# Two-layer decoder trunk on one core: the low-part products of the second layer's feature units at the end, VectorE's post-processing ahead of the next low part, and the parameter loads one place earlier

## The chip, the core and the metric

One core of a Trainium2 chip runs the whole program. Its engines work side by side, each through its own queue in order: TensorE (PE) multiplies, VectorE (DVE), ScalarE (ACT) and GpSimd (POOL) do the elementwise work, and SyncE (SP) issues the DMAs. They wait for each other through semaphores. The metric is the device time of one execution in microseconds, the median of several runs. The kernel before takes 1326.18 us (three runs, 1325.89 to 1326.19).

## What is computed

A causal decoder trunk of two layers on 512 tokens of 1024 features, all float32. In layer 0 a normed input is projected, goes through an mLSTM of four heads and a differential attention of four heads, and is projected back; then a SwiGLU FFN of 2816. Layer 1 is what the change touches:

```python
y = rmsnorm(h, g)
q, k_c, v_c, k_s, v_s, k_w, v_w, gate_pre = split_cols(y @ w_in, ODD_SPLITS)   # 1024, six of 256, 48
q_rot = partial_rope(q, pos)                       # 16 heads of 64, the first 16 features turned
kc = silu(blocks(k_c + pos_k) @ w1_k) @ w2_k       # 31 blocks of 32 tokens; the same for vc
k_s, k_w = partial_rope(k_s, pos), partial_rope(k_w, pos)
out = g0 * attend(q, kc, vc) + g1 * attend(q_rot, top-6 blocks of k_s, v_s) + g2 * attend(q_rot, window of k_w, v_w)
h = h + out @ w_out;  h = h + swiglu_ffn(h)
```

A last RMSNorm follows.

## The kernel before

**Products in three parts.** To keep float32 accuracy on the fast float32r path, each weight w is split in a high part wh = round(w) and a low part wl = w - wh, and so is y. A product is wh*yh + wh*yl + wl*yh, three matmuls for each of the eight slices k of the 1024 features (mm3, lines 734 to 736). The weights come in units: one unit is a 1024 x 128 tile of weights (512 KB). A unit goes through a raw buffer (four of them), its high part is made by ScalarE (split_high, L585, or in two halves L574 and L577), its low part by VectorE (split_low, L604, or in two halves L593 and L596); high and low parts have two buffers each, so the split of unit u + 2 can start only when TensorE is through with unit u (semaphore unit_done). Units in the list HALVED (KW1, Q1, Q2, Q3, Q5, Q6, Q7 in this stage) are split in halves: the first half may start when TensorE has finished half of unit u (semaphore half_read), the second at its end.

**Feature units.** feature_unit waits for the low part of its unit (split_low) and a free PSUM bank, and then issues 24 matmuls of 512 columns, for k = 0..7 the three products of slice k. hidden_unit (C1K and C1V, the first layer of the block compression) issues 12 matmuls of 256 columns and waits for the low part and for the entries cmp_low it reads.

**Order of the second layer's projection.** KC0, KC1, VC0, VC1, KS0, KS1, KW0, C1K0, KW1, Q0, C1K1, Q1, C1K2, Q2, C1K3, Q3, Q4, C1V0, Q5, C1V1, Q6, C1V2, Q7, GT, C1V3, VSW0 to 3. The order is written out by hand and each engine walks it. For each unit u

- ScalarE does split_high(u + 2), then post(u): high parts of the compression's input (cmp_high, L1574), copies of turned keys into both halves of the partitions (L1553), and behind Q4 the copies of the compressed keys (L1508, L1510);
- VectorE does split_low(u + 2), then post(u), which waits for unit_done(u). For keys (KS, KW) post scales the PSUM bank by the angles (L1931, L1932), shuffles (L1934) and subtracts (L1939). For queries it takes the bank (L1828), shuffles (L1903), multiplies (L1913, L1914) and adds (L1918). Between these lie two to four entries cmp_low(e) (L2092), each of which waits for ScalarE's cmp_high(e): KS0 three, KS1 two, KW0 four, KW1 two, Q0 four, Q1 to Q4 three each, Q5 and Q6 two, Q7 none;
- SP loads unit u + 4 into the raw buffer once split_low(u) is done.

**The start.** SP's queue issues in order: the identity, the first quarters of x and of the first weights, then for q = 1, 2, 3 a quarter of x and one unit of weights, then nine small DMAs of per-feature parameters (load_params), the constants, and the rest of the units. TensorE turns the parameters with one transpose (L881) between the products of the second and the third weight unit, ahead of the transposes (L841) of x quarter 3. ScalarE squares x rows (L1453) once all quarters are in.

Of the kernel before, what the change touches and what calls it, by code (L numbers as in the profile page):

```python
# [14 lines left out]
KT = D // P  # L15
# [15 lines left out]
RAW, SPL = 4, 2  # L31
# [51 lines left out]
def run(name, count, first=0):  # L83
    return [(name, first + j) for j in range(count)]
# [8 lines left out]
UNIT_LIST = (L0_UNITS + run("WO0", 8) + run("UP0", 2 * HT) + run("DN0", 16) + L1_UNITS  # L93
             + run("WO1", 8) + run("UP1", 2 * HT) + run("DN1", 16))
UNITS = len(UNIT_LIST)
AT = {unit: u for u, unit in enumerate(UNIT_LIST)}
FIRST = {name: AT[name, 0] for name, _ in UNIT_LIST}
HALVED = [u + 1 for u, (name, _) in enumerate(UNIT_LIST) if name in ("C1K", "C1V") and UNIT_LIST[u + 1][0] != "VSW"]
# [269 lines left out]
def trunk(nc, A, consts, out):  # L368
    with ExitStack() as ctx:
        at = [(nc.sbuf_base + 31) // 32 * 32]  # L370

        def place(name, width, dt=F32, offset=None):

            o = at[0] if offset is None else offset
            if offset is None:
                at[0] += (4 * width + 31) // 32 * 32
            return nc.alloc_sbuf_tensor_at(name, [P, width], dt, offset=o)[:, :]
# [3 lines left out]
        def S(name):  # L381
            if name not in sems:
                sems[name] = ctx.enter_context(nc.semaphore(name))
            return sems[name]
# [6 lines left out]
        yh = place("y_high", KT * T, F32R)  # L391
        yl = place("y_low", KT * T, F32R)
        rinv = place("rinv", T)
        raw = [place(f"raw{s}", UNIT) for s in range(RAW)]
        wh = [place(f"w_high{s}", UNIT, F32R) for s in range(SPL)]
        wl = [place(f"w_low{s}", UNIT, F32R) for s in range(SPL)]
# [128 lines left out]
        def ps(tile):  # L525
            b = BANK[tile][0]
            return abank[b] if b < ABANKS else aux[:, b - ABANKS, :]

        def col(m, n=P):
            return slice(m * n, (m + 1) * n)  # L530

        def tcol(m):
            return slice(m * T, (m + 1) * T)


        def bank_free(tile):
            return S(f"bank_free{BANK[tile][0]}")

        def wait_bank(eng, tile, it=0, per=0):

            n = BANK[tile][1]
            if n:
                eng.wait_ge(bank_free(tile), n + it * per)
# [97 lines left out]
        def _(sp):  # L641
# [4 lines left out]
            def load_features(q):  # L646
                sp.dma_start(x_tiles[:, :, col(q, 256)], x_dram[:, :, col(q, 256)]).then_inc(S(f"x_in{q}"), 16)

            def load_first():
                w = raw[0][:, 0:2 * T].rearrange("p (k n) -> p k n", n=T)  # L650
                for k, (x_in, w_in) in enumerate((("x_first", "w_first"), ("x_in0", "raw_in0"))):
                    sp.dma_start(x_tiles[:, :, col(k)], x_dram[:, :, col(k)]).then_inc(S(x_in), 16)
                    sp.dma_start(w[:, k, :], w_in0[:, k, 3080:3080 + T]).then_inc(S(w_in), 16)

            def load_params():
                for n, name in ((1, "l0_ffn_norm"), (2, "l1_mix_norm"), (3, "l1_ffn_norm"), (4, "final_norm")):
                    sp.dma_start(prow[8 * n:8 * n + 8, 0:P], A[name].rearrange("(m p) -> m p", p=P))\
                      .then_inc(S("params_in"), 16)
                sp.dma_start(prow[C_CONV:C_MLN, 0:P], A["l0_conv_w"].rearrange("j (m p) -> (j m) p", p=P))\
                  .then_inc(S("params_in"), 16)  # L660
                sp.dma_start(prow[C_MLN:C_DFN, 0:P], A["l0_mlstm_norm"]).then_inc(S("params_in"), 16)
                sp.dma_start(prow[C_DFN:C_POSK, 0:P], A["l0_diff_norm"]).then_inc(S("params_in"), 16)
                sp.dma_start(prow[C_POSK:C_POSV, 0:P], A["l1_cmp_pos_k"].rearrange("(c l) d -> c (l d)", l=2))\
                  .then_inc(S("params_in"), 16)
                sp.dma_start(prow[C_POSV:PROWS, 0:P], A["l1_cmp_pos_v"].rearrange("(c l) d -> c (l d)", l=2))\
                  .then_inc(S("params_in"), 16)

            def load_unit(u):
                name, j = stage_of(u)
                flat = raw[u % RAW]  # L670
                tile = flat[:, 0:KT * P].rearrange("p (k n) -> p k n", n=P)
                wide = flat[:, 0:KT * P].rearrange("p (k n) -> p k n", n=T)
                start = {"QK": 0, "O": 1536, "QD": 2056, "KD": 2568, "KC": 1024, "VC": 1280, "Q": 0, "KS": 1536,
                         "KW": 2048}
                if name in start:
                    w = w_in0 if u < len(L0_UNITS) else w_in1
                    load(sp, u, tile, w[:, :, start[name] + j * P:start[name] + (j + 1) * P])
                elif name in ("VM", "VD"):
                    c = 1024 if name == "VM" else 3080
                    load(sp, u, wide, w_in0[:, 2 * j:2 * j + 2, c:c + T])  # L680
                elif name == "VSW":
                    load(sp, u, wide[:, :, 0:256], w_in1[:, 2 * j:2 * j + 2, 1792:2048])
                    load(sp, u, wide[:, :, 256:512], w_in1[:, 2 * j:2 * j + 2, 2304:2560])
                elif name == "IF":
                    load(sp, u, flat[:, 0:KT * 8].rearrange("p (k n) -> p k n", n=8), w_in0[:, :, 2048:2056])
                elif name == "GT":
                    load(sp, u, flat[:, 0:KT * 48].rearrange("p (k n) -> p k n", n=48), w_in1[:, :, 2560:2608])
                elif name in w1:
                    load(sp, u, flat[:, 0:KT * P].rearrange("p (c n) -> p c n", n=256), w1[name][:, 4 * j:4 * j + 4, :])
                else:  # L690
                    load(sp, u, tile, w_out[int(name[2])][:, :, col(j)])
# [14 lines left out]

            load_first()
            for q in range(1, 4):
                load_features(q)
                load_unit(q)  # L710
            load_params()
            sp.dma_start(kc[:, P:K_END], consts[:, P:K_END]).then_inc(S("consts_in"), 16)
            for u in range(RAW, FIRST["UP0"]):
                load_unit(u)
# [16 lines left out]
        def _(pe):  # L731
            def mm3(o, ah, al, bh, bl, first, last):

                pe.matmul(o, ah, bh, start=first, stop=False)  # L734
                pe.matmul(o, ah, bl, start=False, stop=False)  # L735
                return pe.matmul(o, al, bh, start=False, stop=last)  # L736

            def unit_split(u, it=0, per=0):
                pe.wait_ge(S("split_low"), u + 1 + it * per)

            def feature_unit(u, tile, y_ready=None, it=0, per=0, uses=0, mid=None, source=None):

                s = u % SPL
                high, low = source or (yh, yl)
                unit_split(u, it, per)
                wait_bank(pe, tile, it, uses)
                for k in range(KT):
                    if y_ready:
                        pe.wait_ge(S(y_ready[0]), y_ready[1] + k)
                    mm = mm3(ps(tile)[:, :], wh[s][:, col(k)], wl[s][:, col(k)], high[:, tcol(k)], low[:, tcol(k)],  # L750
                             k == 0, k == KT - 1)
                    if mid is not None and k == 3:
                        mid()
                    if k == 3 and u + SPL in HALVED:
                        mm.then_inc(S("half_read"), 1)
                mm.then_inc(S("unit_done"), 1)
# [222 lines left out]
            for s in range(SLOTS):  # L979
                mid = last_spread if s == 0 else (lambda b=2 * s - 5: burst(b)) if s >= 3 else None  # L980
                feature_unit(SLOT0 + s, UNIT_LIST[SLOT0 + s], mid=mid)
                if s >= 2:
                    burst(2 * s - 4)
# [34 lines left out]
            def ffn(layer):  # L1018
                n = 1 + 2 * layer
                u0, up = FIRST[f"UP{layer}"], f"UP{layer}"  # L1020
                feature_unit(u0, (up, 0), ("y_low", 8 * n + 1))
                norm_columns(2 * layer + 1)
                feature_unit(u0 + 1, (up, 1))
# [91 lines left out]
            u = FIRST["KC"]  # L1115
# [47 lines left out]
            for hc in range(2):  # L1163
                mm = pe.matmul(ps(("KCD", 0))[:, 0:P], w2k[:, col(hc)], hid[:, col(hc)],
                               start=(hc == 0), stop=(hc == 1))
# [221 lines left out]
            u = FIRST["WO1"]  # L1387
# [412 lines left out]
        def _(dve):  # L1800
# [467 lines left out]
            for s in range(SLOTS):  # L2268
                u = SLOT0 + s
# [9 lines left out]
                elif name == "QK":  # L2279
                    q = s - 8  # L2280
# [38 lines left out]
                post(u)  # L2319
            ffn(0)  # L2320
            for u in range(FIRST["KC"], FIRST["WO1"]):
                if u < FIRST["WO1"] - 1:
                    split_low(dve, u + SPL)
                post(u)


            def gate_of(i, half, branch):
# [350 lines left out]
```

## Time and profile before

| | |
|---|---|
| median of the runs | 1326.18 us |
| the profiled execution's own time / its span | 1325.6 / 1323.7 us |
| TensorE busy | 99% |
| VectorE, ScalarE, GpSimd busy | 52%, 42%, 15% |
| TensorE's mean granted clock | 0.999 of full speed |
| chain of waits: TensorE, VectorE, ScalarE | 96%, 2%, 1% |
| weight units: issue to landing, median | 3.9 us for the input projection's |
| x quarters of 512 KB: issue to landing, median | 8.3 us |

Busy time is the time in which an engine has an instruction in flight; TensorE's matmuls overlap, so the distance between their starts tells more than their durations. The chain of waits follows the last instruction back through whatever released each step. The mean granted clock is the share of TensorE's full clock that the chip let through.

### The profile page before, as it was taken

The page shows a single profiled execution, that of the slowest core. Times are in us where ns is not written, and L with a number is a line of the kernel's source. Part 1 is how long each engine was busy: PE and PEld are TensorE (multiplying, and loading weights), DVE is VectorE, ACT ScalarE, POOL GpSimd, SP SyncE. Part 2 cuts the span into 40 slices and gives each one's busy share as a digit, 9 for nine tenths or more (in the row PEclk, how much of TensorE's full clock was granted, in tenths as well). Part 3 has the DMA queues.
Part 4 walks back from the last instruction along what each step waited for, and adds up shares of the span by engine and source line. Part 5 has one row for each costly group of instructions (what it writes and reads, how often), then busy time and mean ns, then how long its engine had stood idle before and what let it go on. Part 6 is the DMA issues. An engine that isn't in the chain of part 4 may idle for free.

```text
span 1323.7 us, 17963 instructions
## 1 busy us (share of the span) xinstructions
PE 1313.6 (99%) x6416; PEld 1050.4 (79%) x6416; DVE 692.0 (52%) x1292; ACT 554.7 (42%) x1008; POOL 199.5 (15%) x212
## 2 busy tenths in 40 slices
PE   9999999999999999999999999999999999999998
PEld 7777788888888888888788865568888888888887
DVE  5678886543333333232698778776433333333222
ACT  4436764433333333222274457785333333332222
POOL 2003571221111110100000002112211111110100
PEclk9999999999999999999999999999999999999999
DMA  8332222333333333332244310001333333333311
GB/s 250 82 80 65 65 65 64 96 96 95 95 95 95 95 107 112 106 87 79 80 127 120 95 33 17 1 1 33 98 93 95 96 97 99 100 116 102 104 48 64
DMA packets 206424, 114.11 MB, mean 86 GB/s; under 512 B 5760, under 2 KB 203648, under 8 KB 206240
## 3 DMA queue, kind: packets, MB, share of 16 engines
q1 hardware_dynamic: 205936, 113.03, 29.6%
q0 software_dynamic: 416, 0.35, 0.3%
q8 instruction: 33, 0.54, 0.2%
q14 instruction: 23, 0.19, 0.1%
q10 hardware_dynamic: 16, 0.00, 0.0%
HBM read 111.27 MB, written 2.10 MB: 86 GB/s over the span
## 4 chain that ended last, share of the span: by engine, by line
PE 96%; DVE 2%; issue 1%; ACT 1%; DMA 0%; POOL 0%; SPq 0%; POOLq 0%; DVEq 0%; ACTq 0%
PE acc L734 26%; PE acc L736 26%; PE acc L735 26%; PE acc L1312 3%; PE aux L1299 2%; PE aux L1219 2%; PE acc L1219 1%; PE aux L914 1%; PE acc L1299 1%; PE aux L924 1%; PE acc L1201 1%; PE aux L1180 1%; PE aux L933 0%; PE acc L856 0%; PE acc L865 0%
## 5 line engine op out<-in xcount | busy, mean ns | idle before, releaser
L604 DVE TENSOR_TENSOR w_low<-raw,w_high 128x1024 fp32r<-128x1024 f32 (+2 forms) x184 | 240.3, 1306 | 488.3 <-ACT w_high L585 488.2
L734 PE MATMUL acc<-y_high,w_high 128*128 128x512 f32 x992 | 392.1, 395 | 0.5 <-DVE w_low L596 0.3
L736 PE MATMUL acc<-y_high,w_low 128*128 128x512 f32 x992 | 386.6, 390 | 0.0
L735 PE MATMUL acc<-y_low,w_high 128*128 128x512 f32 x992 | 386.2, 389 | 0.0
L585 ACT ACTIVATE w_high<-raw 128x1024 fp32r<-128x1024 f32 (+2 forms) x185 | 205.0, 1108 | 302.3 <-PE acc L736 296.3
L734 PEld LDWEIGHTS acc<-y_high,w_high 128*128 128x128 f32 x992 | 185.8, 187 | 41.1 <-DVE w_low L596 1.7
L736 PEld LDWEIGHTS acc<-y_high,w_low 128*128 128x128 f32 x992 | 185.7, 187 | 39.9
L735 PEld LDWEIGHTS acc<-y_low,w_high 128*128 128x128 f32 x992 | 185.9, 187 | 38.8 <-issue 0.7
L734 PE MATMUL acc<-ffn_high,w_high 128*128 128x512 f32 (+1 forms) x374 | 141.0, 377 | 0.0
L736 PE MATMUL acc<-ffn_high,w_low 128*128 128x512 f32 (+1 forms) x374 | 140.8, 377 | 0.0
L735 PE MATMUL acc<-ffn_low,w_high 128*128 128x512 f32 (+1 forms) x374 | 140.8, 377 | 0.0
L2547 POOL TENSOR_TENSOR work<-work,work 128x512 f32<-128x512 f32 x44 | 56.9, 1293 | 417.7 <-DVE work L1828 417.7
L1588 ACT ACTIVATE ffn_high<-work 128x512 f32 (+1 forms) x44 | 27.9, 634 | 148.4 <-POOL work L2547 148.4
L734 PEld LDWEIGHTS acc<-ffn_high,w_high 128*128 128x128 f32 x374 | 70.4, 188 | 13.0
L736 PEld LDWEIGHTS acc<-ffn_high,w_low 128*128 128x128 f32 x374 | 70.4, 188 | 12.8
L735 PEld LDWEIGHTS acc<-ffn_low,w_high 128*128 128x128 f32 x374 | 70.4, 188 | 12.8
L1754 ACT ACTIVATE score<-score,neg_max 128x384 f32<-128x384 f32 (+3 forms) x128 | 68.8, 542 | 18.6 <-DVE neg_max L2411 18.5
L2533 POOL TENSOR_TENSOR work<-work,work 128x512 f32<-128x512 f32 x31 | 42.1, 1359 | 225.2 <-ACT work L1405 224.7
L1828 DVE TENSOR_TENSOR work<-acc,rinv 128x512 f32<-128x512 f32 x96 | 65.7, 684 | 12.7 <-ACT rinv L1409 7.2
L1583 ACT ACTIVATE work<-work 128x512 f32<-128x512 f32 x44 | 27.9, 634 | 80.3 <-DVE work L1828 80.3
L2641 POOL TENSOR_TENSOR o_rows<-o_rows,work 128x512 f32<-128x512 f32 x14 | 18.8, 1344 | 189.0 <-DVE work L2433 189.0
L1398 ACT ACTIVATE y_high<-residual,feature_params 128x512 fp32r<-128x512 f32 x31 | 22.1, 723 | 50.0 <-DVE residual L2042 32.0
(348 smaller groups left out, 1663.8 us busy)
## 6 DMA issues: line engine op xcount, KB each, us to landing
raw<-in_l_w_gate_dram SPq DMA_DIRECT2D x44, 512.0 KB, 3.8
raw<-in_l_w_up_dram SPq DMA_DIRECT2D x44, 512.0 KB, 3.8
raw<-in_l_w_down_dram SPq DMA_DIRECT2D x32, 704.0 KB, 4.5
raw<-in_l_w_in_dram SPq DMA_DIRECT2D x43, 512.0 KB, 3.9
raw<-in_l_w_out_dram SPq DMA_DIRECT2D x16, 512.0 KB, 3.6
raw<-in_l_w_in_dram SPq DMA_DIRECT2D x10, 256.0 KB, 3.0
raw<-in_l_cmp_w_k_dram SPq DMA_DIRECT2D x4, 512.0 KB, 3.8
raw<-in_l_cmp_w_v_dram SPq DMA_DIRECT2D x4, 512.0 KB, 3.8
```

The source lines that it names most:

```text
L585: act.activation(dst, src, ACT.Copy).then_inc(S("split_high"), 1)
L604: dve.tensor_tensor(dst, src, high.bitcast(F32), ALU.subtract).then_inc(S("split_low"), 1)
L734: pe.matmul(o, ah, bh, start=first, stop=False)
L735: pe.matmul(o, ah, bl, start=False, stop=False)
L736: return pe.matmul(o, al, bh, start=False, stop=last)
L1219: pe.matmul(scores_at(n), qrot[a, q], k, start=True, stop=True).then_inc(S("s_scores"), 1)
L1299: mm = pe.transpose(turn_bank(("probs", t))[:, col(q)], probs_at(n)[:, col(s)], ident)
L1312: mm = pe.matmul(ps(("OB", b))[64 * g:64 * g + 64, :].rearrange("p (h q) -> p h q", q=P), vsw[:, v:v + HD], probs[:, 4 * g:4 * g + 4, col(s)],
L1754: act.activation(probs_at(n), probs_at(n), ACT.Exp, scale=-1.0, bias=nmx[:, n % 16:n % 16 + 1], accum_out=rsum[:, n % 16:n % 16 + 1]).then ...
L1828: return dve.tensor_tensor(dst, ps(tile)[lo:hi, cols], rinv[lo:hi, cols], ALU.mult)
L2533: pool.tensor_tensor(tmp[0][:, 0:T], tmp[0][:, 0:T], tmp[1 + m % 2][:, 0:T], ALU.add)\
L2547: pool.tensor_tensor(up, tmp[2 * (t % 2)][:, 0:T], up, ALU.mult).then_inc(S("ffn_prod"), 1)
```

## The change

Three edits. The parameter DMAs are issued ahead of x quarter 3 and weight unit 3. Feature units between KC0 and the output projection go through a new function, late_low_unit: it waits for the high part, issues the 16 products with wh, waits for the low part, and issues the 8 products with wl; half_read is given after the 20th matmul. GT, the hidden units and the VSW units stay as they were. VectorE's loop does post(u) ahead of split_low(u + 2) where u is a KS, KW or Q unit and u + 2 lies between KC0 and GT, that is for KS0, KS1, KW0, KW1 and Q0 to Q6.

```diff
--- before.py
+++ after.py
@@ -706,9 +706,10 @@
 
             load_first()
             for q in range(1, 4):
+                if q == 3:
+                    load_params()
                 load_features(q)
                 load_unit(q)
-            load_params()
             sp.dma_start(kc[:, P:K_END], consts[:, P:K_END]).then_inc(S("consts_in"), 16)
             for u in range(RAW, FIRST["UP0"]):
                 load_unit(u)
@@ -738,10 +739,28 @@
             def unit_split(u, it=0, per=0):
                 pe.wait_ge(S("split_low"), u + 1 + it * per)
 
+            def late_low_unit(u, tile):
+
+                s = u % SPL
+                pe.wait_ge(S("split_high"), u + 1)
+                wait_bank(pe, tile)
+                for k in range(KT):
+                    pe.matmul(ps(tile)[:, :], wh[s][:, col(k)], yh[:, tcol(k)], start=(k == 0), stop=False)
+                    pe.matmul(ps(tile)[:, :], wh[s][:, col(k)], yl[:, tcol(k)], start=False, stop=False)
+                unit_split(u)
+                for k in range(KT):
+                    mm = pe.matmul(ps(tile)[:, :], wl[s][:, col(k)], yh[:, tcol(k)], start=False, stop=(k == KT - 1))
+                    if k == 3 and u + SPL in HALVED:
+                        mm.then_inc(S("half_read"), 1)
+                mm.then_inc(S("unit_done"), 1)
+
             def feature_unit(u, tile, y_ready=None, it=0, per=0, uses=0, mid=None, source=None):
 
                 s = u % SPL
                 high, low = source or (yh, yl)
+                if FIRST["KC"] < u < FIRST["WO1"]:
+                    late_low_unit(u, tile)
+                    return
                 unit_split(u, it, per)
                 wait_bank(pe, tile, it, uses)
                 for k in range(KT):
@@ -2319,9 +2338,13 @@
                 post(u)
             ffn(0)
             for u in range(FIRST["KC"], FIRST["WO1"]):
+                late = UNIT_LIST[u][0] in ("KS", "KW", "Q") and FIRST["KC"] < u + SPL < FIRST["GT"]
+                if late:
+                    post(u)
                 if u < FIRST["WO1"] - 1:
                     split_low(dve, u + SPL)
-                post(u)
+                if not late:
+                    post(u)
 
 
             def gate_of(i, half, branch):
```

## Rows read from the trace of the kernel before

**Rows 1.** The page, busy us, share of the span and instructions of each engine:
```profile
PE 1313.6 (99%) x6416; PEld 1050.4 (79%) x6416; DVE 692.0 (52%) x1292; ACT 554.7 (42%) x1008; POOL 199.5 (15%) x212
```

**Rows 2.** One stretch (length, busy by engine, PEclk, DMA), then a row of waits:
```profile
669.75:737.69 67.94, 67.49 (x331) 54.26 (x330) 58.64 (x109) 37.47 (x67) 0.99 (x2) 1.00 0.47 128
...
PEld acc L734 <- DVE w_low L596: 1.7, 6, 0.5
```

**Rows 3.** Timeline of TensorE: start, duration, line, output, shapes, idle before and releaser:
```profile
630.55 0.39 PE L734 MATMUL acc<-y_high,w_high 128*128 128x512 f32 x1
630.78 0.39 PE L735 MATMUL acc<-y_low,w_high 128*128 128x512 f32 x1
...
689.94 0.38 PE L734 MATMUL aux<-w_high,cmp_in_high 128*124 128x256 f32 x1
...
691.47 0.45 PE L734 MATMUL acc<-y_high,w_high 128*128 128x512 f32 x1
...
696.99 0.28 PE L734 MATMUL aux<-w_high,cmp_in_high 128*124 128x256 f32 x1
...
709.89 0.61 PE L1164 MATMUL acc<-cmp_hidden,w2k 128*128 128x128 f32 x4
...
711.62 0.28 PE L736 MATMUL aux<-w_high,cmp_in_low 128*124 128x256 f32 x1
712.19 0.49 PE L734 MATMUL acc<-y_high,w_high 128*128 128x512 f32 x1 [0.29 <-DVE w_low L596]
712.52 0.39 PE L735 MATMUL acc<-y_low,w_high 128*128 128x512 f32 x1
...
717.78 0.28 PE L734 MATMUL aux<-w_high,cmp_in_high 128*124 128x256 f32 x1
```

**Rows 4.** Timeline of VectorE, the posts of KW0, Q0, Q1 and the halves for Q5:
```profile
671.23 0.68 DVE L1931 TENSOR_TENSOR work<-acc,rinv_sin 128x512 f32<-128x512 f32 x1
...
673.99 1.13 DVE L2092 SCALAR_TENSOR_TENSOR cmp_in_low<-k_cmp_dup,feature_params,cmp_in_high 128x124 fp32r<-128x124 f32 x3
...
684.11 0.68 DVE L1828 TENSOR_TENSOR q_raw<-acc,rinv 128x512 f32<-128x512 f32 x1
...
688.66 1.23 DVE L604 TENSOR_TENSOR w_low<-raw,w_high 128x1024 fp32r<-128x1024 f32 x1
...
691.29 0.68 DVE L1828 TENSOR_TENSOR q_raw<-acc,rinv 128x512 f32<-128x512 f32 x1
...
695.45 1.22 DVE L604 TENSOR_TENSOR w_low<-raw,w_high 128x1024 fp32r<-128x1024 f32 x1
...
710.84 0.70 DVE L593 TENSOR_TENSOR w_low<-raw,w_high 128x512 fp32r<-128x512 f32 x1
711.43 0.70 DVE L596 TENSOR_TENSOR w_low<-raw,w_high 128x512 fp32r<-128x512 f32 x1
```

**Rows 5.** Timeline of ScalarE, the entries behind Q4 and the second half for Q6:
```profile
711.98 1.32 ACT L1574 ACTIVATE cmp_in_high<-v_cmp_dup,feature_params 128x124 fp32r<-128x124 f32 x3
...
717.98 0.63 ACT L577 ACTIVATE w_high<-raw 128x512 fp32r<-128x512 f32 x1 [2.03 <-PE acc L736]
```

**Rows 6.** Timeline of the start: SP's queue, TensorE's transposes, ScalarE's squares:
```profile
8.67 0.42 SPq L657 DMA_DIRECT2D param_rows<-in_l_ffn_norm_dram  x1
...
10.11 1.03 PE L841 MATMUL aux<-shape_constants,x_rows 128*128 128x128 f32 x8
...
10.90 1.17 PE L856 MATMUL acc<-w_high,y_high 128*128 128x512 f32 x4
...
12.01 0.42 SPq L712 DMA_DIRECT2D shape_constants<-shape_consts_dram  x1
...
16.48 1.04 PE L841 MATMUL aux<-shape_constants,x_rows 128*128 128x128 f32 x8
...
17.42 0.32 PE L881 MATMUL aux<-shape_constants,param_rows 112*128 112x112 f32 x1
...
19.28 1.05 ACT L1453 ACTIVATE x_squares<-x_rows 128x1024 f32<-128x1024 f32 x1
```

## Prediction

> **What bounds the kernel now.** I read four views, in this order. The page's busy shares say that TensorE sets the time: busy 99% of the span [rows 1]. An edit can then only move the sum of TensorE's gaps, so the second view is the stretch in which the edited code runs. From the first C1K unit to the first product with the compressed keys it takes 67.94 us, and TensorE sits idle in hardly any of it (67.49 busy), VectorE is busy 58.64 [rows 2]: two engines near full, where order matters. The third view, who waited for whom, names what little is lost: TensorE's weight loads waited for the halved low part (L596) six times, 1.7 us in all [rows 2]. The fourth, TensorE's timeline, sizes it. Matmuls of 512 columns start 0.23 apart (0.2267 by long runs of them), so a unit of 24 takes 5.44. C1K2 runs from 689.94 to 691.47 = 1.53, Q2 behind it, which hardly waited, to 696.99 = 5.52, so 0.08 is the change of shape [rows 3]. The stretch holds 7 hidden units, 10 feature-like ones (KW1, Q0 to Q7, GT), 8 changes of shape and 0.51 of small products (two transposes, 0.14, and the key product between Q4 and C1V0, 709.89 to 710.26, 0.37): 7 x 1.53 + 10 x 5.44 + 8 x 0.08 + 0.51 = 66.26. The 67.94 hold **1.7 us of waiting**. The worst case is Q5: the matmul before starts at 711.62, its own first at 712.19, right behind L596's end (711.43 + 0.70), and the next at 712.52 [rows 3, 4]. So a released first matmul starts 0.06 after VectorE's end, and a restart costs some 0.10 more, since the weight load no longer runs ahead.
>
> **Part 1, low products last.** In 15 units (KC1 to Q7 without the hidden ones) TensorE starts on the high part alone, and needs the low part only at matmul 17, 16 x 0.2267 = 3.63 us later. The matmuls and weight loads are the same in number and shape: 0. The high part is in time: ScalarE's second half (L577) starts 0.20 after the unit before the hidden one ends (717.98 against 717.78) and takes 0.63, the hidden unit lasts 1.53 [rows 3, 5]; 0.7 are left. The half_read signal comes at matmul 20 in place of 12, 1.8 later: the first half (L574) before ended long ahead, and now ends about when L577 may start, so it costs nothing there, and a tenth if ScalarE is late. Alone, this part would take away the 1.7.
>
> **Part 2, VectorE's post first.** For KS0, KS1, KW0, KW1 and Q0 to Q6, the copy, rotation and entry work is done ahead of the low part of the unit after next. Before, VectorE first did the two halves and had them 1.5 to 1.6 us after the unit's end. Now, with T the end of feature unit u, the low part of the feature unit behind the hidden one is
> - ready at T + 0.20 (signal; I take ScalarE's, as VectorE's wait for a unit's end does not show bare) + post + 0.60 (pitch of the two halves, 710.84 to 711.43 [rows 4]) + 0.70 + 0.06 = T + 1.56 + post;
> - wanted at T + 1.53 + 0.08 + 3.63 = T + 5.24.
>
> The wait is then post + 1.56 - 5.24, and 0.10 for the restart: **post - 3.58**. The posts by VectorE's own starts [rows 4]: Q0 with four entries 684.11 to 688.66 = 4.55; Q1 with three 691.29 to 695.45 = 4.16 (Q2, Q3, Q4 alike); KW0 with four 671.23 to 673.99, and three entries of 0.34 = 3.78; Q5 and Q6 with two, 4.16 - 0.34 = 3.82. So the waits within units are KW1 0.20, Q1 0.97, Q2 and Q3 0.58 each, Q6 and Q7 0.24 each. Q5 is apart: its entries come from Q4's post, and ScalarE makes their high parts only behind the copies of the key product, from 711.98 on, the first done 0.50 later: T + 2.6, where VectorE would want it at T + 0.20 + 0.73 + 0.62 = T + 1.55 [rows 4, 5]. Post becomes 5.2; TensorE has the 0.37 of the key product and a tenth more to spend: 5.2 - 3.58 - 0.5 = 1.1. C1V0 itself is no feature unit and needs its whole low part at its start, which now stands behind Q3's post and an entry that waits some 0.5 for ScalarE: 0.2. KS0, KS1 and KW1 feed units with a whole unit of 5.44 ahead of them: post 3.1 + low part 1.23 + 0.2 = 4.5, nothing. Sum of new waits 0.20 + 0.97 + 2 x 0.58 + 2 x 0.24 + 1.1 + 0.2 = **4.1 us**.
>
> **Bounds.** The change puts VectorE's start in front of a wait for a unit's end that this trace never shows bare. If it came 0.1 to 0.2 sooner than I take it, six waits shrink by so much, -1; if later, +1. If the restart cost within a unit is 0, -0.7. Both parts net: 4.1 - 1.7 = **+2.4**, with ends +1.0 and +3.8. What follows (C1V3, VSW, the sets) starts later by the same amount; its VectorE work hangs on the same units, so nothing is given back. Loads of raw weights wait for split_low and go out up to 4 us later; they land 3.9 us after issue and are wanted four units (14 us) on: 0.
>
> **Part 3, parameters ahead of the last quarter.** Nine small DMAs (8.67 to 12.01, 3.3 us of SP's queue [rows 6]) go ahead of x quarter 3 and weights 3. TensorE's parameter transpose starts at 17.42, where its eight transposes from 16.48 would have let it start at 17.27 (such a group takes 0.79 until its follower, 10.11 to 10.90): a wait of 0.15 that I put down to the parameters [rows 6]. Gain 0.15, bounds 0 and 0.15, if nothing else is late. Quarter 3, the last DMA but one ahead of them, goes out at about 9.4 and lands some 8.3 later (17.7), the page's median for the three quarters of 512 KB; ScalarE's squares want it at 19.28 [rows 6].
>
> **Sum.** +2.4 - 0.15 = +2.3 on the profiled execution's 1325.6 (span 1323.7 and 1.9 around it): 1327.9. The median of the runs is 0.58 above that execution: **1328.5**.
>
> **A page's rule.** TensorE's granted clock reads 1.00 in the whole stretch, that is the 2.4 GHz level, across a wait of 0.5 at Q5 [rows 2, 3]. The Trainium skill, "TensorE: Matmul & The Clock Gate", "HAM oscillation - how this bites in real kernels", warns that idle gaps between groups of matmuls let the gate return to the slower level. By the row, waits of up to 1.1 cost only themselves; by the rule, a unit behind such a gap could run at half the clock. As a mechanism here: one unit at the 1.2 GHz level takes twice its 5.44, +5.4, so 1334. I give it 2 in 100, since the rows show no fall at half that gap.
>
> **Rivals.**
> - A, the low part is in time after all: VectorE's chain runs tighter behind a bare wait, or overlaps the wait on the unit, so that post + low part stay under 5.1. Then only the 1.7 and 0.15 go: 1324.3, not slower. It decides at a post of 3.6; the posts of 3.1 (KS1, KW1) pass, the 3.8 ones miss by 0.2, and 4.16 and 4.55 speak against it. 10 in 100.
> - B, ScalarE's high entries become the second wait: VectorE wants the first entry at T + 1.55, ScalarE has it at T + 0.20 + 0.54 + 0.50 = 1.24 at best, 0.3 ahead. If the first half of the high part (now asked for at matmul 20) or the key copies push ScalarE by 0.6, six chains slip by 0.3: +2, 1330.5. 18 in 100.
> - C, the front: quarter 3 or weights 3 land behind the squares, and ScalarE hands on a delay up to the last VD unit, +0.7: 1329.2. Against it, the slack of 1.6. 8 in 100.
> - D, the clock, as above. 2 in 100.
> - My forecast, 62 in 100, with 1327.2 to 1329.9 as its own range.
>
> **Chances.** A measurement of this kernel can tell about 0.2%, 2.65 us: under 1323.5 is faster, over 1328.8 slower. The forecast lies 0.3 inside, so its 62 split 38 same and 24 slower. A is same but for 3; B is slower but for 1; C 4 and 4; D slower. Faster 0.03, same 0.50, slower 0.47. The range leaves out most of A and the top of B: 1325.5 to 1330.4.
>
> **What would show it.** After the change, TensorE's first matmul of KW1, Q1, Q2, Q3, Q5, Q6 and Q7 starts without a gap, and a gap stands before matmul 17 of each, in the order Q5, Q1, Q2 = Q3, Q6 = Q7, released by L596; the stretch C1K0 to the first compressed scores is 70.3 long. Part 3 shows in the gap before the parameter transpose going. I am wrong if matmul 17 does not wait (A), if entries of VectorE wait in most units (B), or if the first 30 us grow (C).

## The result, and the profile after

The changed kernel takes **1328.27 us** (median of 15 runs, 1327.91 to 1330.60) against 1326.17 (15 runs, 1325.45 to 1327.08). The ratio is 1.0018, 95% interval 1.0011 to 1.0025: 2.1 us slower, where +2.3 and 1328.5 were forecast. A loss of this size lies just inside the 0.2% that the prediction took as the limit of what can be told, but with 15 runs on each side the interval excludes 1. The profiled execution spans 1326.4 us against 1323.7.

The page's busy line hardly differs; TensorE has 0.3 us more of busy time in a span 2.7 longer [rows 1].

```profile
PE 1313.9 (99%) x6416; PEld 1049.8 (79%) x6416; DVE 692.3 (52%) x1292; ACT 554.3 (42%) x1008; POOL 199.6 (15%) x212
```

The stretch from the first C1K0 product to the first product with the compressed keys (columns as in [rows 2]):

```profile
669.59:740.38 70.79, 67.52 (x332) 53.52 (x331) 58.67 (x108) 37.54 (x67) 0.99 (x2) 1.00 0.46 129
```

It takes 70.79 us where it took 67.94, **+2.85**, with the same work on every engine (the weight loads differ most, by 0.7 us less), and it starts 0.16 earlier. These two make the 2.7 of the span. Who waited for whom, from 640 to 760 us:

```profile
PEld acc L752 <- DVE w_low L596: 6.2, 7, 1.5
...
DVE cmp_in_low L2111 <- ACT cmp_in_high L1593: 1.3, 2, 0.9
```

L752 is the low product of a late unit; PEld is TensorE's weight load. Seven waits of TensorE's weight loads, 6.2 us, stand where there were six of 1.7 in all [rows 2], and they are the seven of the forecast. TensorE's timeline, the first low products of KW1, Q1 and Q5, and the products that follow (a group of eight is one row):

```profile
674.93 2.11 PE L752 MATMUL acc<-y_high,w_low 128*128 128x512 f32 x8
...
688.40 2.11 PE L752 MATMUL acc<-y_high,w_low 128*128 128x512 f32 x8 [0.84 <-DVE w_low L596]
690.35 0.28 PE L735 MATMUL aux<-w_high,cmp_in_high 128*124 128x256 f32 x1
...
718.22 2.11 PE L752 MATMUL acc<-y_high,w_low 128*128 128x512 f32 x8 [1.05 <-DVE w_low L596]
720.17 0.28 PE L735 MATMUL aux<-w_high,cmp_in_high 128*124 128x256 f32 x1
```

From 688.40 to 690.35 eight matmuls take 1.95 us, where 8 x 0.2267 are 1.81: that is the restart, 0.14. VectorE's rows for Q1 show the chain that they wait for; TensorE was through with Q0 at 682.34:

```profile
682.53 0.69 DVE L1847 TENSOR_TENSOR q_raw<-acc,rinv 128x512 f32<-128x512 f32 x1 [1.11 <-PE acc L752]
...
687.06 0.69 DVE L593 TENSOR_TENSOR w_low<-raw,w_high 128x512 fp32r<-128x512 f32 x1
687.66 0.69 DVE L596 TENSOR_TENSOR w_low<-raw,w_high 128x512 fp32r<-128x512 f32 x1
```

VectorE starts 0.19 after the unit's end, idle for 1.11 before it; the post takes 4.53 (4.55 forecast), the pitch of the halves is 0.60, and TensorE follows L596's end (688.35) by 0.05. What each unit lost (gap ahead of the low products beyond the pitch of 0.23, and the restart behind it):

| unit | KW1 | Q1 | Q2 | Q3 | Q5 | Q6 | Q7 | sum |
|---|---|---|---|---|---|---|---|---|
| gap | 0.29 | 1.00 | 0.63 | 0.64 | 1.21 | 0.31 | 0.31 | 4.39 |
| with restart | 0.43 | 1.14 | 0.78 | 0.80 | 1.35 | 0.45 | 0.44 | **5.4** |
| forecast | 0.20 | 0.97 | 0.58 | 0.58 | 1.1 | 0.24 | 0.24 | 3.9 |

### The profile page after: what moved, and what is told of

Read it like the earlier page. It is cut to its first block, busy times and chain, and to the rows that moved or that the text cites. A ratio compares the mean times of both kernels' runs of the same rounds, so it can differ in the third digit from the quotient of the medians.

```text
span 1326.4 us, 17963 instructions
## 1 busy us (share of the span) xinstructions
PE 1313.9 (99%) x6416; PEld 1049.8 (79%) x6416; DVE 692.3 (52%) x1292; ACT 554.3 (42%) x1008; POOL 199.6 (15%) x212
## 4 chain that ended last, share of the span: by engine, by line
PE 93%; DVE 3%; ACT 1%; POOL 1%; issue 1%; POOLq 0%; DVEq 0%; ACTq 0%
PE acc L735 24%; PE acc L737 24%; PE acc L736 24%; PE acc L1331 3%; PE acc L752 2%; PE aux L1318 2%; PE aux L1238 2%; PE acc L1238 1%; PE acc L748 1%; PE acc L749 1%; PE aux L933 1%; PE acc L1318 1%; PE acc L1220 1%; DVE cmp_in_low L2111 1%; PE aux L1199 1%
## 5 line engine op out<-in xcount | busy, mean ns | idle before, releaser
L735 PE MATMUL acc<-y_high,w_high 128*128 128x512 f32 (+1 forms) x872 | 343.9, 394 | 0.0
L737 PE MATMUL acc<-y_high,w_low 128*128 128x512 f32 (+1 forms) x872 | 339.8, 390 | 0.0
L736 PE MATMUL acc<-y_low,w_high 128*128 128x512 f32 (+1 forms) x872 | 339.4, 389 | 0.0
L585 ACT ACTIVATE w_high<-raw 128x1024 fp32r<-128x1024 f32 (+2 forms) x185 | 204.7, 1107 | 303.6 <-PE acc L737 270.3
L737 PEld LDWEIGHTS acc<-y_high,w_low 128*128 128x128 f32 (+1 forms) x872 | 163.1, 187 | 35.5
L735 PEld LDWEIGHTS acc<-y_high,w_high 128*128 128x128 f32 (+1 forms) x872 | 163.3, 187 | 34.6 <-issue 0.8
L736 PEld LDWEIGHTS acc<-y_low,w_high 128*128 128x128 f32 (+1 forms) x872 | 163.3, 187 | 33.7 <-issue 0.5
L748 PE MATMUL acc<-y_high,w_high 128*128 128x512 f32 x120 | 47.4, 395 | 0.0
```

The source lines that it names most:

```text
L585: act.activation(dst, src, ACT.Copy).then_inc(S("split_high"), 1)
L748: pe.matmul(ps(tile)[:, :], wh[s][:, col(k)], yh[:, tcol(k)], start=(k == 0), stop=False)
```

## Experiments

All were built from the kernel after; "before" was run beside each on the same chip (1326.2 to 1326.3). The medians of the experiments are of ten or eleven runs, e4's of two. The stretch is always the one of [rows 2], read from each kernel's own trace.

| kernel | parts | median us | stretch us | ratio to before, 95% |
|---|---|---|---|---|
| before | none | 1326.2 | 67.94 | |
| after | 1, 2, 3 | 1328.27 | 70.79 | 1.0018 (1.0011 to 1.0025) |
| e1_low_last_only | 1 | 1324.37 | 66.29 | 0.9986 (0.9977 to 0.9995) |
| e2_no_post_first | 1, 3 | 1323.71 | 66.29 | 0.9981 (0.9972 to 0.9990) |
| e3_params_only | 3 | 1325.59 | 67.96 | 0.9997 (0.9988 to 1.0007) |
| e4_post_first_only | 2 | 1369.45 | 110.97 | 1.0326 (1.0307 to 1.0345) |
| e5_covered_posts | 1, 3, 2 for KS0, KS1, KW1 | 1324.02 | 66.24 | 0.9982 (0.9973 to 0.9991) |
| e6_only_q0 | 1, 3, 2 for Q0 | 1324.54 | 66.97 | 0.9989 (0.9980 to 0.9998) |
| e7_entries_behind | 1, 3, 2 without entries | 1323.62 | 66.17 | 0.9982 (0.9972 to 0.9991) |
| e8_entries_next | 1, 3, entries a turn later | 1323.73 | 66.15 | 0.9982 (0.9973 to 0.9991) |
| e9_copies_next | e8, key copies later | **1323.14** | 65.73 | 0.9977 (0.9968 to 0.9986) |
| e10_copies_next_old_loads | e9 without 3 | 1324.13 | 65.74 | 0.9983 (0.9974 to 0.9992) |

**Part 1 alone.**

```diff
-                late = UNIT_LIST[u][0] in ("KS", "KW", "Q") and FIRST["KC"] < u + SPL < FIRST["GT"]
+                late = False
```

with the parameter loads put back behind weights 3. Units still go through late_low_unit.

> Part 1 alone: the low products last, VectorE's order and the parameter loads as before. Theory (the whole loss comes from VectorE's post ahead of the low part): the waits at unit starts go and no new ones come, the stretch from C1K0 to the first compressed scores shrinks from 67.9 to about 65.4 us, and the kernel takes 1323.7 us, 0.19% under before. Rival (the new product order itself costs, through the later half_read signal or the second wait within a unit): 1327 to 1328 us.

Measured 1324.37, 1.9 us under before; the stretch is 66.29, where 65.4 was expected. The rival falls: putting the low products last costs nothing here. The 0.9 that the stretch is longer than expected stand in two hidden units, which still want their whole low part at the start: C1K2 waits 0.44 and C1V1 0.26, and each restart adds 0.1. The expectation had left them out, and C1V1's was not there before.

```profile
669.92:736.21 66.29, 65.92 (x332) 53.92 (x330) 58.73 (x109) 37.70 (x67) 0.99 (x2) 1.00 0.48 131
```

and TensorE's row at the start of C1K2:

```profile
689.54 0.38 PE L734 MATMUL aux<-w_high,cmp_in_high 128*124 128x256 f32 x1 [0.28 <-DVE w_low L604]
```

**Parts 1 and 3**: the edit of that diff alone, the parameter loads early as in after.

> Parts 1 and 3, VectorE's order as before. Theory: as part 1 alone less the 0.15 us of the parameter transpose, 1323.5 us; first TensorE work of the second layer 0.15 us earlier. Rival (the parameter loads cost elsewhere in the start): 1324 us or more.

Measured 1323.71, and the same stretch as e1. Against after, whose only difference is part 2, this is 4.6 us, and 70.79 - 66.29 = 4.5 in the stretch: **part 2 costs 4.5 us**, and all of the loss is there.

**Part 3 alone**: late_low_unit is not used and VectorE's order is the one of before.

> Part 3 alone: the parameter loads ahead of x quarter 3 and weights 3, all else as before. Theory: the wait of 0.15 us ahead of the parameter transpose goes and nothing else in the start moves, 1326.1 us, within noise of before; the last quarter of x is in before ScalarE's squares at 19.2 us. Rival (the later quarter or the later weights 3 hold up ScalarE): the first 30 us longer by 0.3 us or more.

Measured 1325.59 beside 1326.24. Alone this is not told from no change, but it points to more than 0.15, and so does e1 against e2 (0.66). I come back to it with e10.

**Part 2 alone**: late_low_unit is not used, so the whole low part is wanted at a unit's start, and the parameter loads are back behind weights 3.

```diff
-                if FIRST["KC"] < u < FIRST["WO1"]:
+                if False:
```

> Part 2 alone: VectorE's post first in the eleven units, product order and parameter loads as before, so that the whole low part is wanted at a unit's start. Theory (the 16 high products cover 3.63 us of the chain post + low part in each of the seven halved units): the seven waits of after, each longer by that: some 29 us of waits in place of 2.5, 1353 us. Rival (the chain is not additive; VectorE catches up in the waits): under 1340 us.

Measured 1369.45 (two runs, 1369.31 and 1369.59), 16 us beyond the theory. The waits are as the theory has them: seven, 30.1 us by the weight loads, in a stretch that grows by 43. The rest is TensorE's clock. The row of waits:

```profile
PEld acc L734 <- DVE w_low L596: 30.1, 7, 4.9
```

TensorE's rows behind the first of them:

```profile
676.04 0.80 PE L734 MATMUL acc<-y_high,w_high 128*128 128x512 f32 x1 [3.73 <-DVE w_low L596]
676.63 0.63 PE L735 MATMUL acc<-y_low,w_high 128*128 128x512 f32 x1
677.06 0.63 PE L736 MATMUL acc<-y_high,w_low 128*128 128x512 f32 x1
```

The granted clock (the column before the last two) in the whole stretch and behind the first wait:

```profile
670.75:781.72 110.97, 82.36 (x331) 65.43 (x330) 58.47 (x108) 37.37 (x67) 0.98 (x2) 0.82 0.28 82
676.00:681.30 5.30, 5.26 (x12) 4.13 (x13) 1.23 (x1) 0.69 (x1) 0.00 (x0) 0.50 0.72 188
```

After an idle gap of 3.73 the granted clock is 0.50, the 1.2 GHz level, for 5.3 us, and matmuls start 0.43 apart in place of 0.23. Such a slow stretch stands behind each of the seven waits (idle for 3.73 to 4.68), for 3 to 6 us. So rival D is a real mechanism at waits of that size. In after, with waits up to 1.2, the clock stayed at 1.00.

**Post first only where a whole unit covers it.**

```diff
-                late = UNIT_LIST[u][0] in ("KS", "KW", "Q") and FIRST["KC"] < u + SPL < FIRST["GT"]
+                late = UNIT_LIST[u] in (("KS", 0), ("KS", 1), ("KW", 1))
```

> All three parts, but VectorE's post goes first only for KS0, KS1 and KW1, where a whole unit of 5.44 us lies ahead of the need. Theory (only posts whose low part is wanted within 5.1 us cost): 1323.5 us, the same as parts 1 and 3, and no wait before a unit's low products. Rival (every post put ahead costs, in proportion, 3 of 11 of the 4.7 us between 1323.5 and 1328.2): 1324.8 us.

Measured 1324.02, stretch 66.24 against 66.29 of e2. Of the 4.5 us of part 2 nothing is here; the proportional rival would have put 1.2 us into the stretch. The 0.3 between the medians is within the spread of the runs.

**Post first only for Q0**, the longest post.

```diff
-                late = UNIT_LIST[u][0] in ("KS", "KW", "Q") and FIRST["KC"] < u + SPL < FIRST["GT"]
+                late = UNIT_LIST[u] == ("Q", 0)
```

> All parts, but VectorE's post goes first only for Q0, the longest post (four entries, 4.55 us). Theory: Q1 waits 1.1 us ahead of its low products as after, and the 0.44 us that C1K2 waits in the kernel with parts 1 and 3 goes, as TensorE comes to it later: 0.7 us more than that kernel, 1324.4 us, a third of a microsecond on the chip's noise but plain in the trace. Rival (a single post is hidden by slack elsewhere): no gap at Q1, 1323.7 us.

Measured 1324.54; the stretch is 0.68 longer than e2's, as the theory's 0.7. One gap is back, and C1K2's has gone, as the row behind it shows (TensorE comes to C1K2 later):

```profile
687.87 2.11 PE L752 MATMUL acc<-y_high,w_low 128*128 128x512 f32 x8 [0.84 <-DVE w_low L596]
689.82 0.28 PE L735 MATMUL aux<-w_high,cmp_in_high 128*124 128x256 f32 x1
```

**The same order with a shorter post**: the entries go behind the low part (post's second argument leaves them out; the loop alone is shown).

```diff
                 if late:
-                    post(u)
+                    post(u, False)
                 if u < FIRST["WO1"] - 1:
                     split_low(dve, u + SPL)
-                if not late:
+                if late:
+                    for e in cmp_entries(UNIT_LIST[u]):
+                        cmp_low(e)
+                else:
                     post(u)
```

> All three parts, but in the eleven units with the post first only the copy and the rotation go ahead; the entries of the compression's input go behind the low part. Theory (what decides is the length of the work ahead of the low part): the post of a Q unit falls from 3.8 to 4.6 us to about 3.3 and its low part is ready 4.9 us after the unit's end, wanted at 5.1: no waits within units or at most 0.1 each, 1323.5 to 1324.3 us. Rival (any post ahead of the low part costs, whatever its length; or ScalarE's entries are what is late): above 1326 us.

Measured 1323.62, stretch 66.17. VectorE's order around the low part is that of after in all eleven units, yet the loss is gone. It starts on Q0 at 682.16, 0.20 after the unit's end, its post takes 3.44, and it has the low part at 686.20 + 0.69 = 686.89, 4.9 after the unit's end, as expected:

```profile
682.16 0.69 DVE L1847 TENSOR_TENSOR q_raw<-acc,rinv 128x512 f32<-128x512 f32 x1 [0.80 <-PE acc L752]
...
686.20 0.69 DVE L596 TENSOR_TENSOR w_low<-raw,w_high 128x512 fp32r<-128x512 f32 x1
```

The low products of no unit lose more than 0.05. One wait is longer than e2's: C1K2, whose low part now stands behind Q0's four entries, waits 0.60 (0.44 in e2), while C1V1's wait of 0.26 is gone. So it is not the order that costs, but the length of what goes ahead: with e4, e5 and e6 this settles the mechanism.

**Towards a better version.** Low part always first, entries behind the next turn's low part (the loop alone is shown; late is no longer used):

```diff
                 if u < FIRST["WO1"] - 1:
                     split_low(dve, u + SPL)
-                if not late:
-                    post(u)
+                for e in cmp_entries(UNIT_LIST[u - 1]):
+                    if UNIT_LIST[u - 1][0] != "VC":
+                        cmp_low(e)
+                post(u, UNIT_LIST[u][0] == "VC")
```

> A version meant to be best: parts 1 and 3, VectorE always makes the low part first, and a unit's compression entries go behind the low part of the next turn, so that the hidden units C1K2 and C1V1, which need their low part whole, get it 0.7 to 1.4 us sooner. Theory: their waits of 0.44 and 0.26 us go, 1323.1 us, and no gap in the stretch but the changes of shape. Rival (entries late for the hidden units that read them): gaps at C1K3 or C1V0, 1324 us or more.

Measured 1323.73, stretch 66.15: a miss, as the stretch hardly moved from e2's 66.29. C1V1's wait went, C1K2's 0.43 stayed, and a new gap of 0.13 and a restart of 0.10 stand at C1K3, a unit that the rival had named: its low part is ready only 0.05 before it starts, and VectorE had worked without a pause since C1K2's. ScalarE's rows show why C1K2 waits: L585 is its high part, and four copies of a window key go ahead of it, though C1K1 had ended at 682.84.

```profile
683.78 2.55 ACT L1572 ACTIVATE k_win_dup<-work 64x512 f32<-64x512 f32 x4
686.36 1.06 ACT L585 ACTIVATE w_high<-raw 128x1024 fp32r<-128x1024 f32 x1
```

The next kernel puts those copies behind it:

```diff
-                    if (name, j) in DUP_AT:
+                    if (name, j) in DUP_AT and (name, j) != ("Q", 0):
                         duplicate_keys(DUP_AT.index((name, j)))
+                elif (name, j) == ("C1K", 1):
+                    duplicate_keys(3)
```

> The version with the low part always first and the entries one turn later, and besides ScalarE copies the second window key behind the high part of C1K2 instead of ahead of it. Theory (the 0.43 us that C1K2 still waits is ScalarE's: its high part starts only when four copies of 2.6 us are through): the gap ahead of C1K2 goes, the stretch falls from 66.15 to 65.7 us, 1323.2 us. Rival (VectorE holds C1K2's low part up): the gap stays.

Measured **1323.14**, the fastest, 3.05 us under before and 5.1 under after. The stretch is 65.73, and of C1K2's gap only 0.08 is left; C1K3's, 0.16 and a restart of 0.11, stayed. ScalarE now makes the high part at 684.58:

```profile
684.58 1.04 ACT L585 ACTIVATE w_high<-raw 128x1024 fp32r<-128x1024 f32 x1
685.53 2.54 ACT L1574 ACTIVATE k_win_dup<-work 64x512 f32<-64x512 f32 x4
```

Its partner, run beside it, has the parameter loads in the old place.

> The same kernel with the parameter loads where they were, behind weights 3. Theory (part 3 is worth some 0.65 us, as the parameters land at about 17.5 us whenever TensorE comes for them, and TensorE comes at 16.8 to 17.3): 0.65 us more than its partner, 1323.9 us, with a wait of 0.1 to 0.8 us ahead of the parameter transpose. Rival (part 3 is worth the 0.15 us forecast): 1323.4 us.

Measured 1324.13, 0.99 more; expected 0.65, and 0.15 by the rival. The three pairs that differ by part 3 alone give 0.65, 0.66 and 0.99. Its trace, e1's and e4's show the wait bare; TensorE's eight transposes, then the parameters', in e10:

```profile
16.10 1.03 PE L859 MATMUL aux<-shape_constants,x_rows 128*128 128x128 f32 x8
17.86 0.31 PE L899 MATMUL aux<-shape_constants,param_rows 112*128 112x112 f32 x1 [0.72 <-DMA param_rows<-in_l_cmp_pos_v_dram]
```

and in after:

```profile
16.41 1.03 PE L860 MATMUL aux<-shape_constants,x_rows 128*128 128x128 f32 x8
17.28 0.26 PE L900 MATMUL aux<-shape_constants,param_rows 112*128 112x112 f32 x1
```

With the loads early the transpose follows the start of the eight by 0.87 in each of the eight kernels that have them so. With the loads late it follows by 0.94 (before), 1.62 (e1), 1.70 (e4) and 1.76 (e10): waits of 0.07, 0.75, 0.83 and 0.89, on average 0.64 us. Over all the traces TensorE is ready for the parameters between 16.8 and 17.7; where it waited it started at 17.4 to 17.9.

## Why the forecast was right, and which terms were not

- **The mechanism** was right in place and order: seven waits within units, released by L596, Q5 longest, then Q1, Q2 = Q3, Q6 = Q7. The gap went where it was forecast to go, and e4 (no cover), e5 (full cover), e6 (one unit) and e7 (shorter work) each moved the time as the formula has it, e4 up to the clock.
- **The readings of VectorE** held: post 4.53 against 4.55, the signal after a unit's end 0.19 against 0.20, pitch 0.60, release 0.05.
- **"Wanted at T + 5.24" was mis-sized**, by 0.17. In after the turn of the 17th matmul comes at T + 5.05 to 5.08 (Q1: 687.17 + 0.23 against 682.34). The 1.53 that I took from C1K2 to Q2 [rows 3] as undisturbed held a wait of C1K2's own: in before it starts 0.35 behind Q1's last matmul, and its second matmul starts 0.22 behind its first, where the next ones are 0.12 apart.

```profile
689.59 0.39 PE L736 MATMUL acc<-y_high,w_low 128*128 128x512 f32 x1
689.94 0.38 PE L734 MATMUL aux<-w_high,cmp_in_high 128*124 128x256 f32 x1
690.16 0.29 PE L735 MATMUL aux<-w_low,cmp_in_high 128*124 128x256 f32 x1
690.28 0.28 PE L736 MATMUL aux<-w_high,cmp_in_low 128*124 128x256 f32 x1
```

In after the same unit takes 1.42 and C1K0 takes 1.40 (669.59 to 670.99). The other 0.06 is the "change of shape" of 0.08: in Q2 it was mostly a second matmul 0.06 late, and in these units of after it is 0.01 to 0.03. The 1.53 stood in both terms. The waiting of before was 67.94 - (70.79 - 5.4) = 2.5, not 1.7, and its gaps and restarts, added up one by one, give 2.55. The new waits came 0.17 longer each, and a restart within a unit cost 0.14 for 0.10. New waits 5.4 (4.1 forecast), old ones 2.5 (1.7): the net is **+2.85 for +2.4**. Much of the error fell out of the difference, as it was in both terms; that was luck.

- **The ends** 1.0 and 3.8 do not follow from the bounds listed ahead of them: -1 and -0.7, and +1, on +2.4 give 0.7 and 3.4. The measured 2.85 lies inside either pair.
- **C1V0**, forecast at 0.2, lost 0.03 to 0.05: VectorE had its low part at 711.77, and it starts at 711.82. The entries did wait for ScalarE, 0.35 in Q3's post (0.5 forecast) and 0.91 in Q4's, which made that post 5.19 for the 5.2 forecast for Q5.
- **Part 3 was mis-sized**: 0.65 to 1.0 for 0.15, and outside the bounds I had given (0 to 0.15). I read one execution's gap as the whole price, and read it too long: I took 0.79 for the eight transposes from a group followed by other work, where 0.87 is what they take ahead of this one, so that trace held a wait of 0.07. It was a race between two arrivals, TensorE's and the parameters', and the profiled execution of before happened to have TensorE late. This error and the one above are of opposite sign and cancel: 2.85 - 0.65 = 2.2, against 2.3 forecast and 2.1 measured. That the median came out within 0.2 us of the forecast is luck.
- **Rivals.** A (in time after all) needed posts of 3.6 or less; e7, with posts of 3.44, shows what it would have looked like. B did not come beyond Q3's and Q4's entries. C did not come: the squares start at 19.20, against 19.28. D did not come at these waits, but e4 shows it at 3.7.
- The statement that part 1 alone takes away the 1.7 held in size (1.65 in the stretch), but by two errors that cancel: it takes away 2.5 and leaves 0.9 at C1K2 and C1V1. It is part 2 that turned this gain into a loss: 5.4 of new waits less those 0.9 are the 4.5 by which after and e2 differ.

## What to carry to other kernels

Moving the products with a late operand to the end of their unit buys a fixed time (here 16 matmuls, 3.6 us; the seven waits of e4, 30.1 us, against after's 6.2 give 3.4 each), and it may be spent once: work put ahead of that operand is free while signal + work + operand stay under cover, and beyond it costs one for one and a restart. Add the chain up unit by unit with the longest case, for an average hides that 3.4 us of work fit and 3.8 did not. Take the "undisturbed" length of a short unit from a place where the unit itself does not start out of a wait (look at the distance to its second matmul), since 0.1 too much in such a measure counts as often as the unit occurs. And before a gap in one profile is taken as a price, look at the same gap in several executions.

## What the hardware did that I had not expected

- After an idle gap of 3.73 us TensorE's granted clock was 0.50 for 5.3 us, in the middle of a kernel that otherwise keeps 1.00 (mean of e4's stretch 0.82). The Trainium skill, "TensorE: Matmul & The Clock Gate", "HAM oscillation - how this bites in real kernels", has this rule, and the trace of e4 agrees. That section's example has waits as long as e4's; in after, gaps of up to 1.2 us left the clock at 1.00, so the prediction had stretched the rule in applying it to waits of 1.1. Of the 43 us by which the stretch grew some 28 are added waits; the other 15 go with the slower clock, some 75 matmuls that follow each other by 0.20 more than at the full one.
- The start differs from one execution to the next by more than this change's terms: in the ten of the twelve profiled executions where they stand in a row of their own, the second four transposes of x start between 5.75 and 7.21 us, though the DMAs up to there are the same. This is why a gap of 0.15 in one profile could stand for 0.65 in the medians.
